# Computing the V projection transposed, with wide matmuls, and transposing it back on TensorE

### What is the reference?

```python
n = rmsnorm(x, norm_mix_g)
proj = n @ w_in
cb, cc, ch, q, k, v, g, a_lr, gate_a, gate_b = jnp.split(proj, SPLIT_POINTS, axis=-1)
...
o_intra = jnp.einsum('bnhij,bnjhv->bnihv', att, v)
...
S = S * dl_c[..., None] + jnp.einsum('bjhk,bjhv->bhkv', kd_c, v_c)
```

### Which lines change?

For each of the head's four blocks of 128 value columns, V is now computed as Q and K are: weight columns stationary, 343 or 388 tokens moving, three PSUM banks out of the two sets of three that alternate. ScalarE copies each bank to a bf16 buffer `vTs` (channels on partitions). After all four, each token tile is brought back to token-major form by four TensorE transposes into bank 6 or 7, and one ScalarE copy of 512 columns writes `vt`. In P3 `vTs` lies over `KE` and `KD`, which are written later in the head. The calls of `batch` move behind the first and the second column block.

```diff
--- before.py
+++ after.py
@@ -488,6 +488,7 @@
             KD = b2("KDp", [128, 2, TP], BF16)
             vt = b2("vtp", [128, 9, 512], BF16)
             kdta = b2("kdtp", [128, 9, 256], BF16)
+            vTs = b2("vTsp", [128, 4, TP], BF16)
             dma(rm[:], rmp_d, None, w=["rm"], eng="pool")
             memset(alr[:], 1.0, ["alr"])
             blk, rk = next_block()
@@ -520,17 +521,23 @@
 
                 for g2 in range(2):
                     vblk, vk = next_block()
-                    for ci, (t0, n) in enumerate(CH_PRE):
-                        bank = 6 + (ci % 2)
-                        for kc in range(KC):
-                            mm(ps[0:n, bank, 0:256], npT[:, kc, t0:t0 + n], vblk[:, kc, :],
-                               kc == 0, kc == KC - 1, ["npT", vk], [PSB(bank)])
-                        act(vt[0:n, ci, g2 * 256:(g2 + 1) * 256], ps[0:n, bank, 0:256], AF.Copy, [PSB(bank)], [("vt", ci)])
-                        if g2 == 0 and ci == 2:
+                    for j in range(2):
+                        c = 2 * g2 + j
+                        banks = next_banks()
+                        mm_a(vblk, vk, j, 128, 16, npT, "npT", NT_PRE, banks)
+                        for i, (t0, tn) in enumerate(NT_PRE):
+                            act(vTs[:, c, t0:t0 + tn], ps[:, banks[i], 0:tn], AF.Copy, [PSB(banks[i])], ["vTs"])
+                        if c == 0:
                             batch(0)
-                        if g2 == 0 and ci == 6:
+                        if c == 1:
                             batch(1)
                     prefetch()
+                for ci, (t0, n) in enumerate(CH_PRE):
+                    bank = 6 + (ci % 2)
+                    for c in range(4):
+                        tr(psb[0:n, bank, c * 128:(c + 1) * 128], vTs[:, c, t0:t0 + n], identb[:, :],
+                           ["vTs", "identb"], [PSB(bank)])
+                    act(vt[0:n, ci, :], psb[0:n, bank, 0:512], AF.Copy, [PSB(bank)], [("vt", ci)])
                 blk, rk = next_block()
                 for dk in range(2):
                     banks = next_banks()
@@ -580,7 +587,9 @@
         sgh = AT("sgh", [128, 4, T], BF16, o_A)
         B = t3("Bo", [128, 2, T])
         QE = t3("QE", [128, 2, T], BF16)
+        o_KE = (t3.off + 63) // 64 * 64
         KE = t3("KE", [128, 2, T], BF16)
+        vTs = AT("vTs", [128, 4, T], BF16, o_KE)
         KD = t3("KD", [128, 2, T], BF16)
         vt = t3("vto", [128, 10, 512], BF16)
         kdta = t3("kdta", [128, 10, 256], BF16)
@@ -622,19 +631,26 @@
                     reads=[("A", dk), "rm"], writes=[("B", dk)])
                 act(A[:, dk, :], B[:, dk, :], AF.Exp, [("B", dk)], [("A", dk)], scale=-1.0 / 16)
 
+            KK = [("KE", 0), ("KE", 1), ("KD", 0), ("KD", 1)]
             for g2 in range(2):
                 vblk, vk = next_block()
-                for ci, (t0, n) in enumerate(TILES_OWN):
-                    bank = 6 + (ci % 2)
-                    for kc in range(KC):
-                        mm(ps[0:n, bank, 0:256], nT[:, kc, t0:t0 + n], vblk[:, kc, :],
-                           kc == 0, kc == KC - 1, ["nT", vk], [PSB(bank)])
-                    act(vt[0:n, ci, g2 * 256:(g2 + 1) * 256], ps[0:n, bank, 0:256], AF.Copy, [PSB(bank)], [("vt", ci)])
-                    if g2 == 0 and ci == 2:
+                for j in range(2):
+                    c = 2 * g2 + j
+                    banks = next_banks()
+                    mm_a(vblk, vk, j, 128, 16, nT, "nT", NT_OWN, banks)
+                    for i, (t0, tn) in enumerate(NT_OWN):
+                        act(vTs[:, c, t0:t0 + tn], ps[:, banks[i], 0:tn], AF.Copy, [PSB(banks[i])] + KK, KK)
+                    if c == 0:
                         batch(0)
-                    if g2 == 0 and ci == 6:
+                    if c == 1:
                         batch(1)
                 prefetch()
+            for ci, (t0, n) in enumerate(TILES_OWN):
+                bank = 6 + (ci % 2)
+                for c in range(4):
+                    tr(psb[0:n, bank, c * 128:(c + 1) * 128], vTs[:, c, t0:t0 + n], identb[:, :],
+                       KK + ["identb"], [PSB(bank)])
+                act(vt[0:n, ci, :], psb[0:n, bank, 0:512], AF.Copy, [PSB(bank)], [("vt", ci)])
             blk, rk = next_block()
             for dk in range(2):
                 banks = next_banks()
```

### Where does the old version spend its time?

One profiled execution on the slowest core, in us unless ns is written; L12 is line 12 of the kernel. 1 busy time (PEld: TensorE's weight loads), 2 busy tenths in 40 slices (PEclk: granted clock), 3 DMA queues, 4 the chain that ended last, 5 costly groups with the idle time before them and its releaser, 6 DMA issues.

```text
span 3605.8 us, 45102 instructions; the slowest of 8 cores (3582.8 to 3605.8 us)
## 1 busy us (share of the span) xinstructions
PE 2890.3 (80%) x16992; PEld 1687.1 (47%) x16992; DVE 1100.3 (31%) x1803; ACT 685.9 (19%) x1333; POOL 177.6 (5%) x336
## 2 busy tenths in 40 slices
PE   4888666685776766899899946979999999899950
PEld 3555453252352433455555522445555555455530
DVE  3222234415325244110233211423443333211014
ACT  2212232222213222100000100112222222000002
POOL 0000000000000000000000000000000000000000
PEclk9887777796887878999999977989999999999985
DMA  5222232632623426344344454224444434344447
GB/s 125 36 36 36 71 93 36 180 66 61 173 47 112 116 36 194 64 67 69 59 65 66 71 100 122 108 55 67 66 68 69 67 65 67 62 85 79 87 113 270
DMA packets 114663, 309.01 MB, mean 86 GB/s; under 512 B 11537, under 2 KB 35025, under 8 KB 106276
## 3 DMA queue, kind: packets, MB, share of 16 engines
q0 software_dynamic: 46800, 158.52, 27.5%
q1 hardware_dynamic: 66330, 138.07, 11.8%
q10 hardware_dynamic: 1320, 9.54, 0.6%
HBM read 399.42 MB, written 65.16 MB: 129 GB/s over the span
## 4 chain that ended last, share of the span: by engine, by line
PE 72%; DMA 10%; DVE 9%; ACT 5%; issue 4%; SPq 0%; DVEq 0%; ACTq 0%; POOL 0%; POOLq 0%
PE ps L281 70%; DMA a_S<-sgla 3%; DMA a_ha<-h_scr 2%; PE ps L284 2%; DMA a_woB<-wo_r 1%; DVE a_Sbf L307 1%; DMA a_woA<-wo_r 1%; DMA a_xt<-xp 1%; DVE a_Sst L307 1%; ACT a_S0b L294 1%; DMA sb_sb_ring<-wflat 1%; ACT a_sq L294 1%; DMA a_xt<-xo 1%; DVE a_og L301 1%; DVE a_ftm L311 1%
## 5 line engine op out<-in xcount | busy, mean ns | idle before, releaser
L281 PE MATMUL ps<-a_nT,sb_sb_ring 128*128 128x388 bf16 (+1 forms) x4272 | 747.8, 335 | 20.0 <-DMA sb_sb_ring<-wflat 11.4
L281 PE MATMUL ps<-a_n2T,sb_sb_ring 128*128 128x388 bf16 x4224 | 699.8, 327 | 0.9 <-DVE a_sprev_g L311 0.9
L281 PEld LDWEIGHTS ps<-a_nT,sb_sb_ring 128*128 128x128 bf16 (+1 forms) x4272 | 424.2, 99 | 341.8 <-issue 59.7
L281 PEld LDWEIGHTS ps<-a_n2T,sb_sb_ring 128*128 128x128 bf16 x4224 | 410.0, 97 | 290.4 <-issue 2.9
L281 PE MATMUL ps<-a_actb,sb_sb_ring 128*128 128x388 bf16 x2112 | 351.3, 327 | 0.0
L322 POOL DMA_DIRECT2D sb_sb_ring<-wflat x306 | 161.6, 528 | 2913.1 <-PE ps L281 1958.8
L281 PEld LDWEIGHTS ps<-a_actb,sb_sb_ring 128*128 128x128 bf16 x2112 | 204.7, 97 | 142.3
L281 PE MATMUL ps<-sb_sb_ring,a_npT 128*128 128x256 bf16 (+1 forms) x1152 | 152.5, 302 | 32.2 <-ACT a_vtp L294 32.2
L281 PE MATMUL ps<-sb_sb_ring,a_nT 128*128 128x256 bf16 (+1 forms) x1280 | 159.3, 291 | 19.5 <-ACT a_vto L294 19.5
L301 DVE TENSOR_SCALAR a_ctmp<-a_gte,sb_sb_cst 128x1036 f32<-128x1036 f32 x88 | 46.0, 523 | 370.9 <-ACT a_gte L294 366.2
L307 DVE SCALAR_TENSOR_TENSOR a_S<-a_S,a_Bo,ps 128x512 f32<-128x512 f32 x128 | 90.2, 745 | 210.8 <-PE ps L281 208.9
(11 more groups left out here) (126 smaller groups left out, 2372.2 us busy)
## 6 DMA issues: line engine op xcount, KB each, us to landing
sb_sb_ring<-wflat POOLq DMA_DIRECT2D x272, 512.0 KB, 5.2
a_S<-sgla SPq DMA_DIRECT2D x128, 256.0 KB, 3.8
o_glas<-a_S SPq DMA_DIRECT2D x128, 256.0 KB, 4.6
a_xt<-xo SPq DMA_DIRECT2D x18, 1024.0 KB, 5.5
h_scr<-a_xt SPq DMA_DIRECT2D x9, 1024.0 KB, 4.0
a_fa<-ff_scr SPq DMA_DIRECT2D x9, 1024.0 KB, 8.7
a_ha<-h_scr SPq DMA_DIRECT2D x9, 1024.0 KB, 12.1
y<-a_ya ACTq DMA_DIRECT2D x9, 1024.0 KB, 7.7
```

The source lines that it names most:

```text
L281: P.op("pe", lambda e: e.matmul(out, lhsT=lhsT, rhs=rhs, start=start, stop=stop), reads=r, writes=w)
```

### What were the times without the change?

| | before |
|---|---|
| median of 3 runs | 3602.43 us |
| lowest run | 3598.02 us |
| profiled execution | 3607.49 us |
| its span on the slowest core (core 7) | 3605.8 us |
| TensorE matmul busy | 2890.3 us (80%) |
| VectorE busy | 1100.3 us (31%) |
| ScalarE busy | 685.9 us (19%) |
| V matmuls in P2, x1152 | 152.5 us busy, 32.2 us idle before them |
| V matmuls in P3, x1280 | 159.3 us busy, 19.5 us idle before them |
| share of TensorE in the chain that ended last | 72% |

### What did the forecast say?

TensorE was taken to bound both GLA stages where the change acts. Prefix heads at 40.4 us against 46.1 save 22 us, own heads at 44.4 against 43.2 add about 5: net 17 less, 3585 us, range 3557 to 3612.

### What happened to the run time?

The kernel now needs 0.79% less time.

The changed kernel takes 3576.73 us (median of 10 runs, 3567.50 at the lowest) against 3602.31 us. The ratio is 0.9921, with a 95% interval from 0.9908 to 0.9934: about 28 us less, with 24 to 33 us inside the interval. Timed again beside the kernel before in a later run it came out alike, at 0.9901 (0.9876 to 0.9927). All ratios here leave out executions in which the cores of one die ran at a visibly lower clock, while the plain medians include them.

A forecast was written before the change was run, and what follows sets the result against it.

The forecast's parts named there:

- Two stops per head and column group's end go: V projection: TensorE's waits for two PSUM banks vanish, 8 us a prefix head, about 5 us an own head.
- Steady wide matmuls cost 28.4 us (prefix) and 31.9 us (own): V projection of one head: 192 wide matmuls at 148 ns each (prefix) or 166 ns each (own).
- The way back costs 8 to 8.5 us a head: After V: a wait for three evictions, about 1.7 us, then 9 or 10 transpose-and-copy rounds, 0.73 us a tile.
- The opposite fear: Transpose rounds not overlapped, 1.5 us each: eight heads lose about 55 us more, about 3640 us; chance of slower 0.04.
- The matmuls behind the pause lose 2 us: Matmuls after the transposes back run slow in each head, put at 2 us, as for the first of V.
- Prefix stage 22 us less, own stage 5 us more, net 17 us less: Stage totals over four heads each: prefix 5.5 us less a head, own about 5 us more in all.
- the own stage's sum: One own head's V: 31.9 + 8.5 + 4 = 44.4 us against 43.2 before.
- Columns alone gain little: V projection: widening matmuls by itself saves little, since steady 256-column matmuls already cost only 111 ns.

### Why was the prediction right?

The main cause of the gain is that TensorE no longer stands still in the V projection waiting for PSUM banks held up by ScalarE's gate batch. With these stops removed alone (token-major V over eight banks) the kernel took 0.980 of its time before, about 72 us less. The change removes the same stops and saves some more with wide matmuls, but hands most of it back on the way back to token-major form, the transposes and the copies behind them: without them it took 0.9696, with them 0.9921, so the way back costs about 81 us (75 us by adding up the stretches of the eight heads in the traces). What remains is the measured 28 us. Whether the changed kernel is rid of the stops by its six banks or by the later place of the gate batch was not tried one by one.

| V projection | stops | way back | ratio to before |
|---|---|---|---|
| narrow, two banks (before) | yes | none | 1 |
| narrow, eight banks | no | none | 0.9800 |
| wide, six banks, constant in place of V in the recurrence | no | left out | 0.9696 |
| wide, six banks, transposed back (the change) | no | bare | 0.9921 |

Point by point:

- *Two stops per head and column group's end go, 8 us a head in the prefix stage and 5 us in the own stage.* Right as to the cause: the V matmuls of a head became one stretch. The words "per head and group" were loose: there are two stops a head, both during the first weight block. Their worth was set too low, since slow matmuls can follow a stop: a prefix head's V fell from 46.1 to 33.8 us when only the stops went, 12.3 us for 8.0 us of idle time.
- *Steady wide matmuls cost 28.4 us (prefix) and 31.9 us (own), and 2 us more at the start.* Measured 30.7 and 34.3 us, against 30.4 and 33.9. The slow start is the granted clock, 0.76 over the first 9.7 us behind the gate matmuls in the prefix head.
- *The way back costs 8 to 8.5 us a head, 0.73 us a tile.* Measured 1.6 + 5.6 = 7.2 us (prefix) and 7.2 to 8.0 us (own), 0.56 to 0.62 us a tile. (By the prediction's own terms ten tiles are 1.7 + 7.3 = 9.0 us, not 8.5, and 46.1 - 40.4 is 5.7 us, not 5.5; both slips are small.) The mechanism was right, two banks alternating behind one ScalarE copy; ScalarE ran its 0.60 us copies back to back, so the rounds overlapped better than assumed. The opposite fear, 1.5 us a round, did not come about.
- *The matmuls behind the pause lose 2 us.* Measured 1.9 to 2.1 us in the prefix heads (14.35 to 16.40 in the second). In the own stage it was 1.9 us in two heads and nothing in the two others (31.88 us as before), so there the charge was too high on average.
- *Prefix stage 22 us less, own stage 5 us more, net 17 us less.* Measured, one stage at a time, 27 us less (18 to 35) and 4 us less (0 to 8). The step that was off is the own stage's sum, 44.4 us for a head against 43.2. Its starting point was read from one head, and the four took 43.3, 43.2, 46.0 and 45.7 us, because in two of them slow matmuls followed the stops; its end was charged too much, for V took 41.8 to 42.5 us and the matmuls behind it lost 0 to 2 us. The forecast of 17 us less was 11 us short of the measured 28, on the right side; the measured time of 3576.7 us lies 8 us under the 3585 forecast, within its range. What the prediction did not ask is what removing the stops alone would gain.

*Columns alone gain little* held as well: with the stops gone in both, wide matmuls without a way back against narrow ones (0.9696 against 0.9800, timed on different chips) are about 37 us, and 28 us by the two stages in the traces (3 to 4.5 us a head from the start of V to the end of the matmuls behind it). That is less than half of what the way back costs.

### What carries over to other kernels?

When an engine stops on PSUM banks because the engine that empties them is stuck in a chain with a third one, count the banks first: spreading the same work over more of them can be an edit of one line a stage (here 72 us) where a new layout also needs a way back (here 75 to 81 us). Price a stop by its idle time and by the slower matmuls that may follow it, read from the granted clock of the stretches before and after, and read every repetition of the loop: here the same stop was followed by slow matmuls in some heads and not in others. When a transposition has to sit between two dense matmul stretches, expect the copy out of PSUM (0.60 us a tile here) to set its cost more than the transposes, and the whole to lie bare unless other matmuls can be issued in between; that last was not tried here.

### What did the runs show of the hardware?

A stop of 4 us with no matmul at all was followed by matmuls at a mean granted clock of 0.81 over 8.9 us, between the two levels of 1.2 and 2.4 GHz, and a pause of 7.2 us in which TensorE did 36 transposes was followed by 0.56 over 4.8 us. The effect is not the same each time. Of the four own heads' Q and K stretches after the transposes on one core, two took 31.88 us, as long as without any pause, and two 33.75 and 33.83 us. Behind stops of 2.4 to 2.5 us in the kernel before, the 64 matmuls took 7.24 us at a clock of 1.00 in two own heads and 8.91 us at 0.81 in the two others.

The Trainium skill (TensorE: Matmul & The Clock Gate, "A second HAM failure mode: psum-queue depth-cycling") describes a kernel that idles between groups of matmuls while it cycles through PSUM banks, and pays for it in lowered clock between bursts. This trace agrees: in the prefix head 0.81 and 0.90 behind the stops with two banks, 1.00 in the same place with eight. The Trainium skill (TensorE: Matmul & The Clock Gate, "HAM oscillation — how this bites in real kernels") also tells of another kernel, in which double-buffering PSUM gave no further gain; here, where two banks were in use already, eight gave 2.0%.
